# Two layers of a hybrid diffusion backbone with experts: the down weights of layer 1 are loaded from ScalarE's queue instead of SyncE's

### What does this kernel compute?

```python
D_MODEL, SEQ, DEPTH, N_EXPERTS, TOP_K, D_EXPERT = 1024, 256, 2, 32, 2, 512

def expert_block(args):
    xb, e = args                                   # the tokens of one block, its expert
    hmid = jax.nn.silu(xb @ e_gate[e]) * (xb @ e_up[e])
    return hmid @ e_down[e]
```

### What was edited?

In layer 1 the loads of the down weights of experts 2 to 31 leave SyncE's program. ScalarE issues each of them with the same wait on `y_full`, behind the activation of the gate of the expert before the one that is loaded. SyncE keeps the loads of gate and up, in the order they had.

```diff
@@ SyncE, if TILED[l] (layer 1)
                     with sp.Fori(1, APART // 2 - 1) as i:
                         for j in range(2):
                             load_hidden(2 * i + j - 1, 2 * i + j + 1, 1 - j)
-                            load_down(2 * i + j - 2, 2 * i + j, j)
                     load_hidden(APART - 3, APART - 1, 1)
-                    load_down(APART - 4, APART - 2, 0)
-                    load_down(APART - 3, APART - 1, 1)
                     load_hidden(APART - 2, APART + 1, 0)
-                    load_down(APART - 2, APART, 0)
                     load_hidden(APART - 1, APART + 2, 1)
-                    load_down(APART - 1, APART + 1, 1)
                     with sp.Fori(APART // 2 + 1, EXPERTS // 2 - 1) as i:
                         for j in range(2):
                             load_hidden(2 * i + j - 1, 2 * i + j + 1, j)
-                            load_down(2 * i + j - 2, 2 * i + j, j)
                     load_hidden(EXPERTS - 3, EXPERTS - 1, 0)
-                    load_down(EXPERTS - 4, EXPERTS - 2, 0)
-                    load_down(EXPERTS - 3, EXPERTS - 1, 1)
@@ ScalarE
-                with act.Fori(0, EXPERTS) as i:
-                    gated(eb + i + 1)
+                def load_down(e, par):
+
+                    act.wait_ge(y_full, 2 * (eb + e - 1))
+                    src = ins["e_down"][l, bass.ds(e, 1)].rearrange("a (p k) n -> p (a k) n", p=P)
+                    act.dma_start(slot_view(3 * par + 2, D), src).then_inc(w_full[3 * par + 2], 16)
+
+                if TILED[l]:
+                    gated(eb + 1)
+                    with act.Fori(0, EXPERTS // 2 - 1) as i:
+                        gated(eb + 2 * i + 2)
+                        load_down(2 * i + 2, 0)
+                        gated(eb + 2 * i + 3)
+                        load_down(2 * i + 3, 1)
+                    gated(eb + EXPERTS)
+                else:
+                    with act.Fori(0, EXPERTS) as i:
+                        gated(eb + i + 1)
```

### What did one profiled run look like?

One profiled execution on the slowest core, in us unless ns is written; L12 is line 12 of the kernel. 1 busy time (PEld: TensorE's weight loads), 2 busy tenths in 40 slices (PEclk: granted clock), 3 DMA queues, 4 the chain that ended last, 5 costly groups with the idle time before them and its releaser, 6 DMA issues.

```text
span 2573.6 us, 45838 instructions
## 1 busy us (share of the span) xinstructions
PE 2466.3 (96%) x19288; PEld 1445.9 (56%) x19289; DVE 1000.9 (39%) x2335; ACT 500.1 (19%) x999; POOL 198.8 (8%) x360
## 2 busy tenths in 40 slices
PE   6999999999998999999999989999999989999998
PEld 2445545454444467777667554567677455554553
DVE  2236546365575342222222251536458531111111
ACT  2022222222232011110111122223223111111111
POOL 3000001000000011111111100000000010000000
PEclk8999999999999999999999999999999989999999
DMA  9111116042434389999899952123466679999996
GB/s 313 66 66 66 50 65 242 21 142 96 123 103 141 121 301 400 415 406 388 346 383 401 347 163 98 66 82 111 151 181 204 224 303 411 415 421 417 419 418 274
DMA packets 134645, 602.30 MB, mean 234 GB/s; under 512 B 14145, under 2 KB 18913, under 8 KB 113857
## 3 DMA queue, kind: packets, MB, share of 16 engines
q1 hardware_dynamic: 115090, 558.14, 56.9%
q0 software_dynamic: 19440, 42.55, 5.4%
HBM read 594.18 MB, written 25.34 MB: 241 GB/s over the span
## 4 chain that ended last, share of the span: by engine, by line
PE 79%; DMA 11%; DVE 6%; issue 2%; ACT 1%; POOL 0%; SPq 0%; DVEq 0%; POOLq 0%; ACTq 0%
PE bank L1607 12%; PE bank L1461 11%; PE bank L1878 8%; PE bank L1870 7%; PE bank L1451 7%; DMA ring<-in_e_gate_dram 5%; PE bank L1620 5%; DMA ring<-in_e_down_dram 4%; PE score_banks L1895 4%; PE bank L1915 3%; PE bank L1778 2%; PE score_banks L1900 2%; PE score_banks L1656 2%; PE turned_banks L1666 2%; PE bank L1680 2%; PE bank L1860 2%
## 5 line engine op out<-in xcount | busy, mean ns | idle before, releaser
L1607 PE MATMUL bank<-HT,ring 128*128 128x512 f32 (+1 forms) x1024 | 342.3, 489 | 0.8 <-ACT scr L1133 0.4
L1461 PE MATMUL bank<-ring,HT 128*128 128x512 f32 (+1 forms) x800 | 297.1, 528 | 0.0
L1878 PE MATMUL bank<-scr,ring 128*64 128x80 f32 x7936 | 283.3, 233 | 4.9 <-issue 3.8
L1878 PEld LDWEIGHTS bank<-scr,ring 128*64 128x64 f32 x7936 | 277.2, 137 | 18.9 <-issue 18.7
L1607 PEld LDWEIGHTS bank<-HT,ring 128*128 128x128 f32 x1024 | 191.3, 191 | 124.8 <-issue 112.5
L1870 PE MATMUL bank<-ring,scr 128*64 128x256 f32 x1984 | 239.1, 392 | 9.0 <-DMA ring<-in_e_gate_dram 5.5
L1461 PEld LDWEIGHTS bank<-ring,HT 128*128 128x128 f32 x800 | 150.0, 191 | 133.5 <-issue 127.5
L1870 PEld LDWEIGHTS bank<-ring,scr 128*64 128x64 f32 x1984 | 137.0, 135 | 108.6 <-issue 16.5
L1451 PE MATMUL bank<-HT,ring 128*128 128x512 f32 (+1 forms) x512 | 195.1, 539 | 1.9 <-ACT HT L1133 1.9
L1404 ACT ACT_TABLE_LOAD x64 | 82.1, 1283 | 371.9 <-DVE scr L2745 191.5
L1451 PEld LDWEIGHTS bank<-HT,ring 128*128 128x128 f32 x512 | 96.2, 190 | 91.6 <-issue 88.4
(11 more groups left out here) (309 smaller groups left out, 2642.8 us busy)
## 6 DMA issues: line engine op xcount, KB each, us to landing
ring<-in_e_down_dram SPq DMA_DIRECT2D x64, 2048.0 KB, 20.2
ring<-in_e_up_dram SPq DMA_DIRECT2D x62, 2048.0 KB, 21.0
ring<-in_e_gate_dram SPq DMA_DIRECT2D x62, 2048.0 KB, 21.1
ring<-in_w_in_dram SPq DMA_DIRECT2D x34, 2048.0 KB, 7.9
ring<-in_w_mod_dram SPq DMA_DIRECT2D x32, 1024.0 KB, 5.3
ring<-in_w_mod_dram SPq DMA_DIRECT2D x8, 2048.0 KB, 21.7
ys<-consts POOLq DMA_DIRECT2D x1, 10240.0 KB, 35.8
ring<-in_w_branch_dram SPq DMA_DIRECT2D x4, 2048.0 KB, 8.0
```

Of the source, the lines that this page charges most:

```text
L1461: m = pe.matmul(bank[:, 0:width], HT[:, k, t * P:t * P + P], w[:, k, 0:width], start=k == 0, stop=k == KT_D - 1)
L1607: m = pe.matmul(bank[:, 0:NQ], w[:, k, (ft % 4) * P:(ft % 4) * P + P], HT[:, k, 0:NQ], start=k == 0, stop=k == KT_D - 1)
L1878: m = pe.matmul(ps[bank][rows_, f * cap:f * cap + cap], w[:, k, f * P + hf * HALF:f * P + hf * HALF + HALF], XTv[:, k, :], start=k == 0, s ...
```

### What were the times without the change?

| | |
|---|---|
| time, median of 3 runs | 2572.48 us (2572.23 to 2573.57) |
| span of the profiled execution | 2573.6 us |
| TensorE busy (matmul) | 2466.3 us, 96% |
| ScalarE busy | 500.1 us, 19% |
| loads of e_gate, e_up (both layers) | 62 and 62 x 2048 KB from the ring's queue, median 21.1 and 21.0 us from issue to landing |
| loads of e_down (both layers) | 64 x 2048 KB, median 20.2 us from issue to landing |
| layer 1's experts | about 2090 to 2563 us of the span |

### What did the forecast say?

In layer 1's experts the loads were taken as slightly slower than TensorE, with DMA engines full; 2572.5 us plus 5 us for a later last gate gave 2577.5 us, 8 times in 10 between 2568 and 2584.

### Faster or slower?

The kernel needs nearly the same time, 0.19% more.

After the change the kernel takes 2576.68 us (median of 19 executions, 2572.59 to 2581.88), beside 2572.23 us before it (19 executions, 2570.14 to 2574.22). The ratio is 1.0019, with a 95% interval of 1.0012 to 1.0025: about 4.5 us longer.

A forecast was written before the change was run, and what follows sets the result against it.

The forecast's parts named there:

- the two streams are nearly equal, and the loads a little slower: Layer 1's experts: TensorE needs 14.37 us per expert, its three loads 15.0 us at 419 GB/s, side by side.
- the down load is issued no earlier and ScalarE has time for it: Layer 1's down loads: same wait condition, due in SyncE's issue order, so nothing issued much earlier; ScalarE has time.
- two queues share the engines, so that downs run at about half the rate and land early: Layer 1's loads, an estimate: down loads get about half the rate, need a third of the bytes, and land early.
- the last gate would land 5 us later, from one down load of 2.10 MB ahead of it: End of layer 1's loads: one more down load served before the last gate, 5.0 us at 419 GB/s.
- The 32 us: From the end of the last gate wait, 2541.60, to the kernel's end: TensorE's own work, following unchanged.
- the stream as a whole ends when it did: Layer 1's expert loads: no byte removed, so all loads together end when they did before; only service order moves.
- the delay is one that shows at the last gate: Layer 1's last gate lands some 5 us later, and the 32 us behind it follow unchanged.
- The way to the other side: Layer 1's experts: fuller DMA engines, loads within 14.37 us, gate waits vanish; about 2563 us; faster by over 0.2%: 0.19.
- The 10.5 us: TensorE's gate waits in layer 1's experts, counted at the weight loads, which would vanish if two queues filled DMA better.

### Why was the prediction right in direction and size, and which of its steps missed?

The forecast was 2577.5 us, 5 us more than before; 2576.68 us was measured, 4.5 us more. The main cause: alone in a queue of their own, the down loads are served ahead of gate and up loads that TensorE needs sooner. The rate is that of before (418 and 420 GB/s beside 418 and 419 in the same two windows), and the last load of the stage lands 464.0 us after the first gate matmul of layer 1 instead of 465.4. But the down load of expert 18 lands 7.9 us earlier and idles in its slot, while the gate and the up of expert 19 land 4.2 and 5.4 us later and hold up TensorE. Two runs show that it is the split and not the engine: with all loads issued by ScalarE in one queue the kernel took 2572.23 us, the time of before; with the queues swapped, so that SyncE issued the downs, it took 2578.44 us.

Point by point:

- **That the two streams are nearly equal, and the loads a little slower** (14.37 us of TensorE per expert, 15.0 us of loads): held. After the change the rate was 416 to 420 GB/s, but for one pause of 1.7 us.
- **That the down load is issued no earlier and ScalarE has time for it**: held. The down load of expert 18 was issued 5.3 us later than before and still landed 7.9 us earlier. With all 88 loads issued by ScalarE instead of 30 nothing was lost (2572.23 us beside 2572.48).
- **That two queues share the engines, so that downs run at about half the rate and land early**: held; it was called an estimate, and the trace after the change now shows it. Once its packets move, a down load takes 9.6 us and gets 51% of the bytes. From issue to landing it is 14.2 us instead of 20.9, and some 25 instead of 21.6 us for the other two. The Trainium skill says, in "DMA: Bandwidth & Descriptors", section "Queues, rings and completion order", that each DMA engine takes turns between the queues for which it has work. This trace agrees with its 51%. In the section "Issuing engines are not separate DMA queues" the same page of the Trainium skill says that transfers started by different engines run on the same DMA engines and interleave; the unchanged 418 and 420 GB/s agree.
- **That the last gate would land 5 us later, from one down load of 2.10 MB ahead of it**: the mechanism held, the term was sized a little too large. Counted from the first gate of layer 1, the last gate landed 3.8 us later and was used 4.0 us later (454.3 beside 450.3 us). The way from it to the end became 0.7 us shorter (2572.8 - 2087.2 - 454.3 = 31.3 us beside 2573.6 - 2091.3 - 450.3 = 32.0 us), so that this one execution shows some 3.3 us; the medians differ by 4.5 us, and 5 us were forecast. That 4.5 came so close to 5 is in part luck, and the ratio of 1.0019 lies just within 0.2%, which had a chance of 0.36, less than the 0.45 of a larger rise. The 32 us were called TensorE's own work; the last 9.7 us of them are the closing steps on ScalarE and VectorE, which changes nothing in the sum.
- **That the stream as a whole ends when it did**: held, as its last landing shows (464.0 beside 465.4 us).
- **That the delay is one that shows at the last gate**: this step missed. The delay did come once and did not grow with every expert, as one down load ahead of the rest would have it: the gate matmuls start 1.4 us later at expert 12, 3.7 us at 14, 4.1 us at 18, 5.0 us at 20 and at 25, and 4.0 us at 31. But it is full by expert 20, and it is mostly taken at up loads, none of which was waited for before. At the matmuls TensorE waited 5.5 us for gates before; now it waits 7.3 us for ups and 0.7 us for a gate. In one queue the up of expert 19 landed 5.8 us behind its gate and was read 6.1 us behind it; with downs served in between it landed 7.0 us behind. Some of the delay is made up again between expert 20 and the end.
- **The way to the other side**, better filled DMA engines and no more waits: no run showed it. The engines were full before (share 1.00 to 1.01), and a second queue did not move more. The 10.5 us that this way would win were also too many: at the matmuls the same waits are 5.5 us, and 2572.5 less 10.5 is 2562 and not 2563.

What stays open is a small part. With every load cut in two by rows and the halves in two queues in the old order, the kernel took 2578.76 us, with the same halves in one queue 2576.13 us. There a second queue cost 2.6 us with the two halves of a load in step to within 1.2 us and no wait for an up load, at a slightly lower rate (408 to 415 GB/s beside 413 to 416); the executions of the two kernels overlap (2575.62 to 2581.02 us, and 2573.31 to 2578.05). The change itself shows no lower rate, so this cost is not read from its trace, but it isn't ruled out that a part of the 4.5 us, in executions other than the profiled one, is of this kind.

### What carries over to other kernels?

One queue in the order of use is a priority list; a second queue tore it up here, for the DMA engines gave 51% of the bytes to a down load that was not needed yet, at the cost of gates and ups that were. Where the DMA engines are full, as here at a share of 1.00 to 1.01, a load that lands early has taken its time from another: compare landing with use for every load before moving one to another queue. And align two traces at the start of the stage that the change touches: here the slower kernel's profiled span was 0.8 us the shorter one.

### What did the runs show of the hardware that was not expected?

- A load that covers 64 partitions instead of 128, with the other half issued from the other engine, let the DMA engines move only 237 to 283 GB/s at a busy share of 1.00; the same loads cut by rows, with all 128 partitions in each half, went at 408 to 415 GB/s. Only the combination with two queues was tried.
- The sixteen parts of one load do not land together, and the spread grows along the stage: in the kernel before 1.0 us for the gate of expert 2 (12.6 to 13.6 us after the first gate), 6.5 us for that of 19 (268.8 to 275.3), 11.2 us for that of 31 (438.9 to 450.1). TensorE waits for the last part. With the downs in their own queue the spread of the gate of 19 rose to 12.6 us (266.9 to 279.5), and that of the down of 19 was 0.6 us (293.5 to 294.1).
